# A decoder layer streamed through a ring of weight slots: four places for high parts in place of three, and six raw slots in place of seven

## What was changed

The ring of high parts has four places instead of three. The array `raw` has six slots instead of seven, from the first piece to the last; the greedy choice is made again with the slots that are left, so pieces move to other slots. The order of the stream and of every engine's work stays.

```diff
-RAW_SLOTS, LATE_SLOTS, LAST_SLOTS = 7, 6, 5
-SPLIT_SLOTS = 3
+RAW_SLOTS, LATE_SLOTS, LAST_SLOTS = 6, 6, 5
+SPLIT_SLOTS = 4
```

## What the kernel has to compute

```python
u = split(x @ w_in)                        # pool, conv, sparse attention (C), block attention (D)
mix = concat([y_pool, y_conv, y_dsa, y_nsa])
x = layernorm(alpha * x + mix @ w_out)
gate, up = split(x @ w_gate_up)            # D_MODEL 2048, D_FF 5632
x = layernorm(alpha * x + (silu(gate) * up) @ w_down)
```

## The kernel as it stood

| | before |
|---|---|
| time, median of 3 runs | 642.85 us (640.31 to 643.97) |
| profiled execution: its time, its span | 638.98 us, 637.2 us |
| spans of the 8 cores | 631.5 to 637.2 us |
| TensorE, VectorE, ScalarE busy | 91%, 78%, 64% of the span |
| load queue q1 | 199.41 MB, 93.3% of 16 engines' span |
| a weight piece, issue to landing (median) | 19.0 us (`raw`), 25.6 us (`raw_late`), 27.6 us (`raw_last`) |

### One profiled run, no edit

One profiled execution on the slowest core, in us unless ns is written; L12 is line 12 of the kernel. 1 busy time (PEld: TensorE's weight loads), 2 busy tenths in 40 slices (PEclk: granted clock), 3 DMA queues, 4 the chain that ended last, 5 costly groups with the idle time before them and its releaser, 6 DMA issues.

```text
span 637.2 us, 6722 instructions; the slowest of 8 cores (631.5 to 637.2 us)
## 1 busy us (share of the span) xinstructions
PE 577.9 (91%) x2686; PEld 441.2 (69%) x2686; DVE 499.7 (78%) x407; ACT 408.4 (64%) x339; POOL 32.9 (5%) x27
## 2 busy tenths in 40 slices
PE   7899999999999998969999999999978979787794
PEld 6577776679987864647777677777756757565583
DVE  2666679869457797779797989898877778777795
ACT  3566645254368885767686877787766666666671
POOL 0000000023600012000000000000000000000000
PEclk9999999999999999899999999999998989999998
DMA  8999999896789999999999999999999999999960
GB/s 208 327 322 322 333 316 323 282 324 210 301 287 328 346 343 348 337 318 348 340 344 345 329 329 344 346 342 340 328 338 344 340 340 338 338 340 343 346 248 34
DMA packets 29663, 201.61 MB, mean 316 GB/s; under 512 B 3320, under 2 KB 3320, under 8 KB 7104
## 3 DMA queue, kind: packets, MB, share of 16 engines
q1 hardware_dynamic: 29232, 199.41, 93.3%
q0 software_dynamic: 400, 1.78, 0.8%
HBM read 200.65 MB, written 0.52 MB: 316 GB/s over the span
## 4 chain that ended last, share of the span: by engine, by line
PE 50%; DMA 25%; DVE 15%; ACT 6%; SPq 1%; issue 1%; DVEq 0%; ACTq 0%
DMA raw<-in_weights 11%; DMA raw_late<-in_weights 11%; ACT w_hi L1089 6%; DVE raw_low L503 5%; PE psum L641 4%; PE psum L684 4%; DVE raw_late_low L503 4%; PE psum L686 4%; PE psum L685 4%; PE psum L642 4%; DMA raw_mix<-in_weights 3%; DVE raw_last_low L503 3%; PE psum L604 3%; PE psum L606 3%; PE psum L605 3%; PE psum L704 2%
## 5 line engine op out<-in xcount | busy, mean ns | idle before, releaser
L1089 ACT CAST w_hi<-raw 128x2048 fp32r<-128x2048 f32 (+2 forms) x84 | 155.6, 1859 | 102.3 <-DMA raw<-in_weights 34.3
L503 DVE TENSOR_TENSOR raw_low<-raw,w_hi 128x2048 fp32r<-128x2048 f32 (+1 forms) x80 | 178.5, 2238 | 53.2 <-ACT w_hi L1089 52.8
L641 PE MATMUL psum<-w_hi,own 128*128 128x512 f32 x400 | 168.7, 422 | 33.3 <-DVE raw_last_low L503 12.3
L641 PEld LDWEIGHTS psum<-w_hi,own 128*128 128x128 f32 x400 | 76.9, 192 | 74.4 <-DVE raw_low L503 17.9
L503 DVE TENSOR_TENSOR raw_late_low<-raw_late,w_hi 128x2048 fp32r<-128x2048 f32 x48 | 110.1, 2297 | 19.5 <-ACT w_hi L1089 19.4
L1089 ACT CAST w_hi<-raw_late 128x2048 fp32r<-128x2048 f32 x48 | 91.4, 1909 | 31.5 <-DMA raw_late<-in_weights 18.9
L503 DVE TENSOR_TENSOR raw_last_low<-raw_last,w_hi 128x2048 fp32r<-128x2048 f32 x36 | 81.9, 2288 | 13.7 <-ACT w_hi L1089 13.7
L1089 ACT CAST w_hi<-raw_last 128x2048 fp32r<-128x2048 f32 x37 | 70.4, 1909 | 27.0 <-DMA raw_last<-in_weights 17.6
L684 PE MATMUL psum<-w_hi,hidden 128*128 128x512 f32 x176 | 71.2, 405 | 6.4 <-DVE raw_low L503 4.1
L642 PE MATMUL psum<-raw_low,own 128*128 128x512 f32 x188 | 74.7, 397 | 0.0
L686 PE MATMUL psum<-w_hi,hidden 128*128 128x512 f32 x176 | 68.6, 390 | 0.0
(11 more groups left out here) (247 smaller groups left out, 842.8 us busy)
## 6 DMA issues: line engine op xcount, KB each, us to landing
raw<-in_weights SPq DMA_DIRECT2D x85, 1024.0 KB, 19.0
raw_late<-in_weights SPq DMA_DIRECT2D x48, 1024.0 KB, 25.6
raw_last<-in_weights SPq DMA_DIRECT2D x38, 1024.0 KB, 27.6
raw<-in_x SPq DMA_DIRECT2D x6, 512.0 KB, 15.5
raw_spare<-in_weights SPq DMA_DIRECT2D x3, 1024.0 KB, 13.4
raw_early<-in_weights SPq DMA_DIRECT2D x3, 768.0 KB, 13.2
raw<-in_weights SPq DMA_DIRECT2D x3, 768.0 KB, 9.2
raw_early<-in_weights SPq DMA_DIRECT2D x2, 1024.0 KB, 9.2
```

The source lines that it names most:

```text
L503: engine.tensor_tensor(lo, raw_of(n), hi.bitcast(F32), ALU.subtract).then_inc(done, 1)
L641: nc.tensor.matmul(psum[:, bank, :], own[:, k, :], hi[:, cols], start=k == 0, stop=False)
L1089: nc.scalar.copy(parts_of(at)[0], raw_of(at)).then_inc(hi_done, 1)
```

## Expected

The prediction took the loads to bound the kernel from about 180 us on. A loss of 3.1 us less about 0.6 us made 2.5 us on 642.85: 645.3 us, with 641.5 to 649.5 us for 8 times in 10.

## Measured

New time over old: 1.0052, so slower.

| | before | after |
|---|---|---|
| time, median of 10 runs each, side by side | 641.47 us | 644.88 us |
| ratio, 95% interval | | 1.0052 (1.0030 to 1.0074) |
| profiled execution: its time, its span | 638.98 us, 637.2 us | 645.96 us, 644.2 us |
| spans of the 8 cores | 631.5 to 637.2 us | 636.2 to 644.2 us |
| load queue q1, share of 16 engines' span | 93.3% | 92.0% |

The kernel became slower by half a per cent, 3.3 us of 641.5.

What follows compares the result with a forecast made beforehand.

Steps and rivals of the forecast that it cites:

- The loads set the end, and a split piece that is ready sooner does not move it: From about 180 us to the last pieces, transfer engines stay busy at 340 to 344 GB/s; the amount loaded by 180 us decides.
- One slot less makes the lead of the loads over TensorE one piece smaller at the end of the last stretch in which they stall for slots, 3.1 us, and nothing later wins it back: At the end of 120 to 180 us, the lead shrinks by 1024 KB, 3.1 us at 340 GB/s; no later idle load time.
- The loads fall behind for want of slots between 120 and 180 us: Between 120 and 180 us the load share is 0.79, 12.6 us idle; busy TensorE holds the slots and the queue waits.
- The fourth place gives back about 0.6 us: Before 200 us, fewer ScalarE waits free slots perhaps 0 to 2 us sooner, counted as about 0.6 us gained.
- The other side: ScalarE's freedom wins some 6 of the 12.6 us idle between 120 and 180 us: Between 120 and 180 us, earlier small work and casts end TensorE's short waits; about 640 us; faster by over 0.5%: 0.15.
- its main term: At the end of 120 to 180 us, the lost slot costs one piece of load lead, 3.1 us.
- the term of the fourth place: Before 200 us, slots coming free sooner were to give back about 0.6 us.
- The largest chance: For the whole kernel's time, a change within 0.5% was given 0.48.

## Looking back

### Why the prediction was right, and in which steps it was not

The prediction said 645.3 us, 0.4% slower; measured were 644.88 us and 0.52% (0.30 to 0.74). The main cause is the lost raw slot: with six raw slots and the old three places the kernel lost 0.45% (0.29 to 0.61) alone, 2.9 us of 638.6.

*The loads set the end, and a split piece that is ready sooner does not move it.* Right. From 300 to 600 us the loads of every core have a share of 1.00 in every kernel here, at 339 to 341 GB/s. The fourth place cut ScalarE's waits for a place between 30 and 200 us from 47.9 to 16.2 us. From 300 to 420 us TensorE ran some 525 products in place of 503 on the cores with a granted clock of 1.00, and 474 to 481 on those with 0.81 to 0.84; the loads moved 339 to 340 GB/s on both, and the kernel was still slower.

*One slot less makes the lead of the loads over TensorE one piece smaller at the end of the last stretch in which they stall for slots, 3.1 us, and nothing later wins it back.* Right, and this is the main cause. Six slots with three places had about 1.0 MB less loaded by 250 us, and the mean span of all cores was 3.1 us longer (0.5 either way). What counts is the slot at the end of the stall, near 180 us: given to a six-slot ring from 176 us on it made the loss nil (ratio 1.0006), from 240 us on it did not help (1.0049), and taken away at 176 us it cost most of the loss or all of it (1.0041; the mean span was 2.3 us longer).

*The loads fall behind for want of slots between 120 and 180 us.* Right but incomplete, for the new idle time lay elsewhere. On the cores that load more slowly in the first 40 us it stayed as it was in this stretch, 11.8 us before and 12.1 after, and grew between 40 and 120 us, 1.2 us before and 5.0 after. The prediction's stretches of the loads began at 120 us. This early idle time in itself is harmless: with the seventh slot from 176 us on it was still there (5.8 us), and the time was that of before, since the stall that followed gave it back (7.8 us idle in place of 11.8).

*The fourth place gives back about 0.6 us.* Wrong. No run shows this gain, and the trace has a new cost: ScalarE's earlier cast let GpSimd's split run at the same time as VectorE's last split before the first norm, which took 6.65 us in place of 2.28. TensorE waited, ran its next products at the lower clock, and the norm came some 7 us later; the loads idled 1.0 to 1.4 us between 260 and 270 us. With GpSimd held back until VectorE's copies were done, this idle time was gone. In the measured time the two were not told apart (1.0058 with and 1.0039 without the overlap, each to 0.002), nor either from six slots with three places (1.0045).

*The other side: ScalarE's freedom wins some 6 of the 12.6 us idle between 120 and 180 us.* It did not happen: that idle time did not shrink (11.8 and 12.1 us), and TensorE was busy for 60.00 of 60 us before and after.

So the sum came out near because its main term was right; the term of the fourth place, a gain, was a cost in the trace and nothing measurable in the time. That the two times agree to 0.4 us is in part luck: the sum started from 642.85 us, where the kernel before measured 641.47 beside the change, and added 2.5 us, where 3.3 came. The largest chance stood on a change within 0.5%; the measured 0.52% lies just outside, which the interval does not decide.

### What to carry to other kernels

In a stream that is bound by its loads, a slot of the ring is worth one piece of lead at the end of the last stall for slots. Here it was worth nothing before that moment (the kernel lost nothing with the seventh slot only from 176 us on), and it came too late afterwards (from 240 us on it won nothing). So look for that moment in the stretches, and lend the memory to others ahead of it; whether it can be lent after it was not tried. A count of idle load time in an early stretch says little by itself; compare the bytes loaded once the loads have stopped stalling (here 1.0 MB less by 250 us, one piece). And an engine that is freed will start another one's work sooner: look at what that then overlaps with, even where the freed engine was not what bound the kernel (here GpSimd's split, which came to lie beside VectorE's).

### What the runs showed of the hardware

- Two splits with both inputs in SBUF, one on VectorE and one on GpSimd, did not run side by side: the later one, 0.13 us behind on all eight cores, stood still for the whole of the other (6.65 us in place of 2.28, with GpSimd's 4.62 us before its own), and the trace counts the standing still as busy time.
- After 5.13 us without work TensorE ran its next eight products in 6.68 us, with a granted clock of 0.50 (the lower of its two levels, 1.2 and 2.4 GHz) from 248 to 251 us; after 0.79 us without work the same products took 3.67 us at 1.00.
- Neighbouring cores start unequally: in the first 40 us one of each two moved 275 to 283 GB/s and the other mostly 305 to 313, in every kernel. Before, the cores with the high start ended at 631.5 to 633.9 us, those with the low start at 635.1 to 637.2 us.
- With four places the granted clock of TensorE was lower in many executions, by twos of neighbouring cores: in the runs behind the ratios it was below 0.96 as a mean in 88 of 208 records of single cores, against 2 of 312 in the experiments with three places. Core 6 after, from 300 to 360 us (columns as above), shows 0.81 between its two levels; core 6 of before, with TensorE busy 57.53 us and waiting for splits in between, had 1.00 there:

```profile
300.00:360.00 60.00, 60.00 (x230) 47.40 (x229) 49.86 (x28) 40.34 (x27) 0.00 (x0) 0.81 1.00 342
```

  The loads ran on at 342 GB/s. A cost of the lower clock is not shown: the cores below 0.96 had a mean span of 640.0 us and the others 639.8 us in the runs of the result above, 638.4 and 636.6 us where the whole change was run again (only 8 records below), and 636.4 and 637.0 us with GpSimd held back.
